# The sample tokens' output product on four column groups of TensorE, the sums joined in the product that turns the rows

### What is the reference?

```python
mixed = jnp.einsum('bte,ed->btd', jnp.concatenate([h_a, y_b], axis=-1), w_out)   # e = 2048, d = 1024
x = x + g1 * mixed
h2 = rmsnorm(x, norm2_g) * (1 + sc2) + sh2
x = x + g2 * peer_ffn(h2, w_query, sub_keys, peer_u, peer_v)
```

### What does the change do?

The 16 row tiles are dealt to four groups: row tile k writes its 8 sums to partitions 32 (k mod 4) and on. The accumulator (all 128 partitions) is cleared once by VectorE ahead of it, the copy takes all 128 partitions, and the turn is a product with a 128 x 8 matrix `sum8` that has ones where the partition is 32 g + column, so that it adds the four groups as it turns. `rows` now covers 128 partitions of `junk`.

```diff
+    GROUPS = 4
...
+        sum8 = sb("sum8_sm", [P, B])
         junk = sb("junk_sm", [P, KD, P])
         zero = junk[0:SPLIT, :, :].rearrange("p a b -> p (a b)")
-        rows = junk[0:B, :, :].rearrange("p a b -> p (a b)")
+        rows = junk[:, :, :].rearrange("p a b -> p (a b)")
...
                     k = 2 * (w - 8) + i
+                    at = 32 * (k % GROUPS)
                     for c in range(2):
-                        mm = nc.tensor.matmul(pv[0][0:B, c, :], sample_of(k), tile_of(w)[:, i, c * 512:(c + 1) * 512], start=(k == 0), stop=(k == 2 * KD - 1))
+                        mm = nc.tensor.matmul(pv[0][at:at + B, c, :], sample_of(k), tile_of(w)[:, i, c * 512:(c + 1) * 512], start=(k < GROUPS), stop=(k >= 2 * KD - GROUPS))
...
             for k in range(KD):
-                mm = nc.tensor.transpose(ph[:, k * B:(k + 1) * B], rows[:, k * P:(k + 1) * P], S.ident[0:B, 0:B])
+                mm = nc.tensor.matmul(ph[:, k * B:(k + 1) * B], rows[:, k * P:(k + 1) * P], sum8[:, :], start=True, stop=True)
...
-            copy(halves(rows), pv[0][0:B, :, :]).then_inc(e["s_rows"], 1)
+            copy(halves(rows), pv[0][:, :, :]).then_inc(e["s_rows"], 1)
...
+            V.tensor_copy(sum8[:, :], S.sum9[:, 0:B])
...
                 if t == T_YS:
+                    V.memset(pv[0][:, :, :], 0.0)
```

### What did one profiled run look like?

One profiled execution on the slowest core, in us unless ns is written; L12 is line 12 of the kernel. 1 busy time (PEld: TensorE's weight loads), 2 busy tenths in 40 slices (PEclk: granted clock), 3 DMA queues, 4 the chain that ended last, 5 costly groups with the idle time before them and its releaser, 6 DMA issues.

```text
span 2426.2 us, 34102 instructions
## 1 busy us (share of the span) xinstructions
PE 2295.1 (95%) x12935; PEld 1956.2 (81%) x12935; DVE 1560.2 (64%) x3461; ACT 893.0 (37%) x1175; POOL 882.0 (36%) x428
## 2 busy tenths in 40 slices
PE   5999999868998999999989999999999999999998
PEld 4998899746648888888778888888888888888886
DVE  4766579464713158888889997786565555555552
ACT  3434455561122143323335554455332222222221
POOL 1333246154524337557510210000454444444441
PEclk9999999987998999999999999999999999999999
DMA  7221122646645255555546897586664555445540
GB/s 272 70 88 55 57 73 70 187 142 198 202 175 134 81 135 143 145 142 141 134 126 187 255 266 204 160 234 186 239 237 179 207 200 198 176 187 207 191 155 35
DMA packets 307412, 392.73 MB, mean 162 GB/s; under 512 B 14545, under 2 KB 257637, under 8 KB 302914
## 3 DMA queue, kind: packets, MB, share of 16 engines
q1 hardware_dynamic: 212162, 302.86, 40.3%
q10 hardware_dynamic: 91664, 75.54, 9.5%
q0 software_dynamic: 3456, 12.58, 1.6%
HBM read 305.70 MB, written 81.26 MB: 159 GB/s over the span
## 4 chain that ended last, share of the span: by engine, by line
PE 59%; DVE 3%; POOL 2%; issue 0%; ACT 0%; DMA 0%; DVEq 0%; ACTq 0%; POOLq 0%
PE bank L2597 29%; PE bank L2052 25%; PE bank L2548 4%; POOL utL_hid L2035 2%; DVE work L2271 1%; DVE work L2272 1%; PE bank L2553 1%; PE bank L2538 1%; DVE utL_hid L2042 0%; DVE ut_hid L2022 0%; DVE work L1980 0%; DVE work L1964 0%; POOL work L1964 0%; DVE work L2426 0%; PE bank L2617 0%
## 5 line engine op out<-in xcount | busy, mean ns | idle before, releaser
L2052 PE MATMUL bank<-pH,utH_hid 128*128 128x512 f32 x1024 | 406.1, 397 | 4.5 <-POOL utL_hid L2035 4.5
L2052 PE MATMUL bank<-pH,utL_hid 128*128 128x512 f32 x1024 | 400.0, 391 | 0.0
L2052 PE MATMUL bank<-pL,utH_hid 128*128 128x512 f32 x1024 | 400.0, 391 | 0.0
L2597 PE MATMUL bank<-area,work 128*128 128x512 f32 x1536 | 350.8, 389 | 0.0
L2597 PEld LDWEIGHTS bank<-area,work 128*128 128x128 f32 x1536 | 288.4, 188 | 59.7
L2209 POOL TENSOR_TENSOR work<-work,work 128x1024 fp32r<-128x1024 f32 x64 | 155.8, 2436 | 368.5 <-ACT work L2456 368.5
L2035 POOL TENSOR_TENSOR utL_hid<-ut_hid,utH_hid 128x1024 fp32r<-128x1024 f32 x66 | 182.5, 2767 | 175.8 <-PE bank L2052 147.7
L864 PE MATMUL ps_in<-hH_in,wH_in 128*128 128x260 f32 x816 | 237.4, 291 | 2.4 <-DVE projarea L915 1.4
L2370 DVE TENSOR_TENSOR utL_hid<-u_hid,utH_hid 128x512 fp32r<-128x512 f32 x64 | 147.5, 2305 | 135.3 <-ACT utH_hid L2460 135.3
L864 PE MATMUL ps_in<-hL_in,wH_in 128*128 128x260 f32 x816 | 231.8, 284 | 0.0
L864 PE MATMUL ps_in<-hH_in,wL_in 128*128 128x260 f32 x816 | 231.5, 284 | 0.0
(11 more groups left out here) (533 smaller groups left out, 4470.6 us busy)
## 6 DMA issues: line engine op xcount, KB each, us to landing
u_hid<-in_peer_u_dram SPq DMA_DIRECT2D x256, 256.0 KB, 5.0
work<-in_peer_v_dram SPq DMA_DIRECT2D x64, 1024.0 KB, 4.8
hidden_dram<-ge_hid ACTq DMA_DIRECT2D x64, 512.0 KB, 2.7
gates_dram<-area ACTq DMA_DIRECT2D x16, 2048.0 KB, 12.2
wb_in<-in_w_in_dram SPq DMA_DIRECT2D x26, 1024.0 KB, 5.1
wstage<-in_w_ada_dram SPq DMA_DIRECT2D x32, 512.0 KB, 5.0
area<-hidden_dram SPq DMA_DIRECT2D x16, 1024.0 KB
area<-gates_dram SPq DMA_DIRECT2D x16, 1024.0 KB
```

The source lines that it names most:

```text
L2052: mm = self.nc.tensor.matmul(self.pa[u % 2][:, :], w[:, k, :], x[:, k, :], start=(n == 0), stop=(n == 3 * KD - 1))
L2597: mm = nc.tensor.matmul(bank[k], v[s][:, j, cols], w[s][:, j, :], start=(start and x == 0), stop=(stop and x == 2))
```

### How long did it take before?

| what | value |
| --- | --- |
| time, median of 3 runs | 2430.07 us (2429.48 to 2434.43) |
| profiled execution: its time / its span | 2427.98 us / 2426.2 us |
| mean granted TensorE clock | 0.974 |
| TensorE busy | 2295.1 us (95%) |
| first record of the samples' product (L1527) starts | 693.80 us |
| norm sum over all partitions (L1531), inside it | 704.20 us, 1.13 us long |
| ScalarE's copy of the sums (L1540) starts | 722.63 us, 1.01 us long |
| the turns (L1534) start | 723.69 us |
| VectorE's two last operations (L1714, L1715) | 724.47 us and 724.73 us, 0.23 and 0.22 us long |
| first busy instruction of the query phase | 726.35 us |

### What did the forecast say?

TensorE was taken to set the pace, its eight-sample product a 27.4 us stream; 12.7 us less for the product and 1.3 us more for the turn gave 11.4 us of gain: 2418.7 us, range 2414.5 to 2424.0.

### Did it help?

New time over old: 0.9952, so close to no change.

The changed kernel took 2421.17 us (median of 6 runs, 2420.32 to 2424.20) against 2434.41 us for the kernel before (median of 6, 2429.48 to 2437.08). The ratio is 0.9952, with a 95% interval of 0.9940 to 0.9964: about 11.7 us less, between 8.8 and 14.6.

A forecast was written before the change was run, and what follows sets the result against it.

The forecast's parts named there:

- this case: Samples' product, strongest way to no gain: groups do not overlap, product stays 27.4 us, longer turn adds 1.3 us, giving 2431.5 us.
- the first groups to overlap would be two, not four: Samples' product: loads of a group's third and fourth record hold back the next group, halving the stream to 13.7 us.
- the weight stream would give little beyond that: Samples' product: weight transfers, 8.42 MB at about 400 GB/s from 687 to 709, allow only a microsecond or two more.
- the product on two overlapping groups would end 12.7 us earlier: Samples' product: 13.7 us of stream, the 1.1 us norm sum and a little draining end near 709.7, 12.7 us earlier.
- a little draining: End of the samples' product: small allowance besides the halved stream and the 1.1 us norm sum, ending near 709.7.
- the turn would cost 1.3 us more and the copy nothing: After the product: eight full 128-row products make the turn 1.3 us longer; the copy stays at 1.0 us, row length unchanged.
- clearing the sums costs nothing, since VectorE has idle time there: Clearing the sums: about 1 us on VectorE, which has some 5 us idle there, so no cost.
- all of it reaches the end: Behind the barrier: nothing was prefetched during the product, so all of the 11.4 us should reach the end.

### Why was the prediction right, and where it missed?

The time came where it was forecast: 2418.7 us with a range of 2414.5 to 2424.0, against 2421.17 measured. The gain was forecast as 11.4 us and measured as 11.7. It counts from 2434.41 us, where the forecast counted from 2430.07, the time of the kernel before that was known then. The mechanism held; three terms of the sum missed, two of them too low on the gain and one too high, and that they nearly cancelled is luck.

- **The main cause.** The eight-sample product loads only 8 columns of TensorE's array, and on one column group each pair of records took 0.86 us. On four groups it overlaps until the weights no longer arrive in time. From the first record of the product to the next stage it was 32.52 us before and 19.79 after. With everything else of the change kept and one group in place of four it was 33.83 us, and the kernel was 0.13% slower than before (interval 0 to 0.25%), about 3 us. So all of the gain is the overlap. (The forecast gave this case 1.3 us for the turn alone; it left out the clearing, and 2430.07 and 1.3 make 2431.4, not 2431.5.)
- **That the first groups to overlap would be two, not four: missed.** The prediction took it that four records in a row for one group would hold back the next group, ending the product 12.7 us earlier. In the changed kernel eight weight loads of four groups start at the same instant and 16 records take 1.92 us, against 7.03 with one group. Without the transfers of the last six tiles the whole product took 9.99 us up to the copy, where a hold-back would have left some 15. The Trainium skill, "TensorE: Matmul & The Clock Gate", Part 3 (Packing small matmuls), says that small matmuls in different tiles of the array run at the same time, and the trace agrees (7.03 us to 1.92). The same part of the Trainium skill, under "The mechanism", says that matmuls keep program order in start and end; here that can't hold for the starts, since the program gives each group four records in a row and a strict order would let the second group start only with the first one's last records. The measurement decides.
- **That the weight stream would give little beyond that: held, and it became the limit.** Up to the copy the product took 14.80 us in place of 28.83, 14.0 us less where 12.7 were put down. It stops there because the 1 MB tiles come about 2.57 us apart and their products take 1.9. With two groups the stretch to the next stage was 20.13 us, with four 19.79: having only two groups overlap would have cost 0.34 us, because the transfers cap the product all the same.
- **That the product on two overlapping groups would end 12.7 us earlier: missed by 1.0 us.** The forecast halved the stream of 27.4 us (13.7 us less), and then let the product end 1.1 us after stream and norm sum for "a little draining", where it had allowed next to none before the change. With two groups the product took 15.14 us up to the copy, against 28.83 before: 13.7 us less, the full half of the stream. So of the 1.3 us by which 12.7 fell short of 14.0, 1.0 is this allowance and 0.3 the two groups more.
- **That the turn would cost 1.3 us more and the copy nothing: held.** From the start of the copy to the next stage it was 3.69 us before and 4.99 after.
- **That clearing the sums costs nothing, since VectorE has idle time there: missed.** VectorE had 4.88 us to spare, but not in that place. The clearing (0.91 us) stands ahead of four short operations that TensorE's next sum of squares needs, and it pushed them onto a GpSimd operation: two of them took 1.14 and 2.31 us in place of 0.23. From the eviction (VectorE's read of a finished prompt sum) ahead of it to the samples' product the kernel took 28.88 us against 26.71: TensorE waited 0.37 us, and it was busy 1.80 us longer with the same products, at a mean granted clock of 0.88 against 0.94. With the clearing moved behind those operations it took 26.70; whether the whole kernel is faster for it, the times can't tell (0.9955 of the kernel before against 0.9952). Over four traces that have it early the cost was 1.2 to 3.8 us. The Trainium skill, "SBUF — State Buffer", section "Who interferes with whom", says that a VectorE instruction with two inputs in SBUF contends with a GpSimd instruction that reads SBUF, and that the contention is an exclusive lock, so that one of them waits for the other. The trace agrees for the two long operations: they have two such inputs, and each ended 0.08 us after GpSimd's. In the kernel before, an eviction, which has one input in PSUM, ran beside a GpSimd operation and took 0.74 us. The first of the four short operations fits less well: it also has two inputs in SBUF and took 0.21 us, although GpSimd's recorded span covers it. The recorded start of a GpSimd operation is only rough, so this is left open.
- **That all of it reaches the end: held.** From the start of the next stage to the end it was 1699.9 us before and 1700.4 after. The reason given, that nothing behind the barrier was prefetched during the product, was not quite so: the first 1 MB of the query weights is loaded during it in both kernels. After the change that load landed at about 718.0 us, still 4 us ahead of the next stage, so nothing waited for it.

The sum by the traces is 14.0 less 1.3 less 2.2, that is 10.5 us, within the measured 8.8 to 14.6. In the forecast the draining (1.0 us too little gain) and the missed overlap (0.3 us too little) stood against the missed clearing (2.2 us too much); that the total came out close is no proof of its terms.

How far the lower clock was caused by TensorE's wait was not isolated. In the two traces with the longest wait (1.9 us) the clock was at 0.53 over the 6 us behind it, in the two without the early clearing at 1.00. But with one group the clock was low (0.52) in the 6 us from the eviction on, TensorE did not have to wait for the late operation at all, and it was still busy 1.2 us longer with the same products. The clock and the wait were only moved together, by moving the clearing.

### What carries over to other kernels?

A product whose stationary operand has few columns can be dealt to column groups of the array, and it pays until the moving operand's arrival takes over: work out the transfer's microseconds per tile first, for here two groups were already within 0.34 us of four. Put a cheap clearing where nothing waits behind it, not where the engine has idle time on average: 0.9 us ahead of a dependent chain cost 1.2 to 3.8. And cut two traces at common marks before they are compared: here 6.3 us of difference stood ahead of the two stages in which the change acts.

### What did the runs show of the hardware?

- Four column groups overlap fully even when the program gives each of them four records in a row: 16 records of 512 float32 columns in 1.92 us, against 7.03 us on one group and 3.61 us on two.
- Two VectorE operations of 64 columns, 0.22 or 0.23 us when they ran ahead of GpSimd's, lasted 1.14 and 2.31 us beside GpSimd operations of 512 and 1024 columns, and ended 0.08 us after these.
- Over the same products TensorE was busy 25.81 us at a mean granted clock of 0.94, and 27.02 to 27.66 us at 0.88 to 0.89.
- The same instructions, from the start to the fifth eviction, took 668.28 to 673.37 us from one profiled run to another.
